# A two-layer decoder trunk in float32: weight matrices laid out on the host in column blocks

### Which function is being tuned?

```python
h = x
for i in range(2):
    a_in = rms_norm(h, attn_norm[i])
    if i == 0:   # proj = a_in @ fox_w_in, 2048 x (4*2048 + 16): q, k, v, gate, f_logit
        h = h + fox_attention(a_in, fox_w_in[0], fox_b_f[0], fox_qk_norm[0], fox_w_out[0])
    else:        # a_in @ diff_w_in, 2048 x 3*2048: q, k, v
        h = h + diff_attention(a_in, diff_w_in[0], diff_lambda[0], diff_subln[0], diff_w_out[0], rel_bias, lambda_init)
    # conv_ffn: g, u = split(h @ w_in); (gelu(conv(g)) * u) @ w_out
    h = h + conv_ffn(rms_norm(h, ffn_norm[i]), ffn_w_in[i], ffn_conv_w[i], ffn_conv_b[i], ffn_w_out[i])
return rms_norm(h, final_norm)
```

### What does the change do?

Every weight matrix is laid out anew on the host (`column_blocks`): first by blocks of 256 columns, in a block by partition, in a partition by chunk of rows. The chunks that a unit takes for one partition are then one piece of 4 x 256 numbers, 4 KB (3 KB where a unit has 3 chunks), the pieces of neighbouring partitions are 16 KB apart (44 KB in `ffn_w_out`), and a block of a matrix with 2048 rows is 2 MB in one piece. `load` picks a block by its number where it picked a column. The 16 columns of the forget gate become an input of their own, `fox_w_f`, ordered by partition, so that a partition reads 1 KB in one piece. Nothing else is changed: the same units in the same order, the same semaphores, the same work on all engines.

```diff
@@ the SP queue @@
-        def load(const, i, stride, weights, k0, nk, column):
+        def load(const, i, stride, weights, k0, nk, n):
             s = const % RING
             sp.wait_ge(lo_ready, const + i * stride + 1)
-            src = weights.rearrange("(k p) n -> p k n", p=P)
-            sp.dma_start(raw[:, s, 0:nk, :], src[:, k0:k0 + nk, bass.ds(column, BLOCK)]).then_inc(landed[s], 16)
+            src = weights[bass.ds(n, 1), :, k0:k0 + nk, :].rearrange("b p k c -> (b p) k c")
+            sp.dma_start(raw[:, s, 0:nk, :], src).then_inc(landed[s], 16)
...
-                for b, column in enumerate(first_columns):
-                    load_block(unit0 + b * UD, i, per, weights, D_SIZES, i * BLOCK + column)
+                for b, n in enumerate(first_blocks):
+                    load_block(unit0 + b * UD, i, per, weights, D_SIZES, i + n)
...
-        load_pairs(U_FOX, FOX_UNITS, fox_w_in[0], [0, D, 3 * D, 2 * D], True)
+        load_pairs(U_FOX, FOX_UNITS, fox_w_in, [0, PAIRS, 3 * PAIRS, 2 * PAIRS], True)
...
-                load_block(U_GU[layer] + UD, i, GU_UNITS, ffn_w_in[layer], D_SIZES, i * BLOCK + F)
+                load_block(U_GU[layer] + UD, i, GU_UNITS, ffn_w_in[layer], D_SIZES, i + FFN_BLOCKS)
...
@@ the ACT queue @@
-        act.dma_start(f_raw[:, :, :],
-                      fox_w_in[0].rearrange("(k p) n -> p k n", p=P)[:, :, 4 * D:4 * D + HEADS]).then_inc(misc_landed, 16)
+        act.dma_start(f_raw[:, :, :], fox_w_f).then_inc(misc_landed, 16)
...
@@ on the host @@
+def column_blocks(weights):
+    rows, columns = weights.shape
+    split = weights.reshape(rows // P, P, columns // BLOCK, BLOCK)
+    return np.ascontiguousarray(split.transpose(2, 1, 0, 3))
+
+def laid_out(inputs):
+    arrays = {name: np.asarray(a) for name, a in inputs.items()}
+    fox_w_in = arrays["fox_w_in"][0]
+    arrays["fox_w_in"] = column_blocks(fox_w_in[:, :4 * D])
+    arrays["fox_w_f"] = fox_w_in[:, 4 * D:].reshape(DC, P, HEADS).transpose(1, 0, 2)
+    for name in ("fox_w_out", "diff_w_in", "diff_w_out"):
+        arrays[name] = column_blocks(arrays[name][0])
+    for name in ("ffn_w_in", "ffn_w_out"):
+        arrays[name] = np.stack([column_blocks(w) for w in arrays[name]])
+    arrays["buckets"] = bucket_table()
+    return {name: np.ascontiguousarray(a) for name, a in arrays.items()}
```

More of the change, by code:

```diff
@@ L99, in bucket_table, with trunk @@
     return table
-def trunk(nc, x, attn_norm, ffn_norm, final_norm, fox_w_in, fox_b_f, fox_qk_norm, fox_w_out, diff_w_in, diff_lambda,
-          diff_subln, diff_w_out, rel_bias, ffn_w_in, ffn_conv_w, ffn_conv_b, ffn_w_out, buckets, out):
+def trunk(nc, x, attn_norm, ffn_norm, final_norm, fox_w_in, fox_w_f, fox_b_f, fox_qk_norm, fox_w_out, diff_w_in,
+          diff_lambda, diff_subln, diff_w_out, rel_bias, ffn_w_in, ffn_conv_w, ffn_conv_b, ffn_w_out, buckets, out):
     ctx = ExitStack()
@@ L302, in _, with load_block, load_pairs @@
         sp.wait_ge(rows_landed, 16 * 13)
-        def load(const, i, stride, weights, k0, nk, column):
+        def load(const, i, stride, weights, k0, nk, n):
             s = const % RING
             sp.wait_ge(lo_ready, const + i * stride + 1)
-            src = weights.rearrange("(k p) n -> p k n", p=P)
-            sp.dma_start(raw[:, s, 0:nk, :], src[:, k0:k0 + nk, bass.ds(column, BLOCK)]).then_inc(landed[s], 16)
-        def load_block(const, i, stride, weights, sizes, column):
+            src = weights[bass.ds(n, 1), :, k0:k0 + nk, :].rearrange("b p k c -> (b p) k c")
+            sp.dma_start(raw[:, s, 0:nk, :], src).then_inc(landed[s], 16)
+        def load_block(const, i, stride, weights, sizes, n):
             k = 0
             for j, nk in enumerate(sizes):
-                load(const + j, i, stride, weights, k, nk, column)
+                load(const + j, i, stride, weights, k, nk, n)
                 k += nk
-        def load_pairs(unit0, per, weights, first_columns, peeled):
+        def load_pairs(unit0, per, weights, first_blocks, peeled):
             def body(i):
-                for b, column in enumerate(first_columns):
-                    load_block(unit0 + b * UD, i, per, weights, D_SIZES, i * BLOCK + column)
+                for b, n in enumerate(first_blocks):
+                    load_block(unit0 + b * UD, i, per, weights, D_SIZES, i + n)
             if peeled:
@@ L324, in load_pairs @@
                 body(i)
-        load_pairs(U_FOX, FOX_UNITS, fox_w_in[0], [0, D, 3 * D, 2 * D], True)
-        load_pairs(U_FOX_OUT, UD, fox_w_out[0], [0], False)
+        load_pairs(U_FOX, FOX_UNITS, fox_w_in, [0, PAIRS, 3 * PAIRS, 2 * PAIRS], True)
+        load_pairs(U_FOX_OUT, UD, fox_w_out, [0], False)
         for layer in range(DEPTH):
             if layer == 1:
-                load_pairs(U_DIFF, DIFF_UNITS, diff_w_in[0], [0, D, 2 * D], False)
-                load_pairs(U_DIFF_OUT, UD, diff_w_out[0], [0], False)
+                load_pairs(U_DIFF, DIFF_UNITS, diff_w_in, [0, PAIRS, 2 * PAIRS], False)
+                load_pairs(U_DIFF_OUT, UD, diff_w_out, [0], False)
             with sp.Fori(0, FFN_BLOCKS) as i:
-                load_block(U_GU[layer], i, GU_UNITS, ffn_w_in[layer], D_SIZES, i * BLOCK)
-                load_block(U_GU[layer] + UD, i, GU_UNITS, ffn_w_in[layer], D_SIZES, i * BLOCK + F)
+                load_block(U_GU[layer], i, GU_UNITS, ffn_w_in[layer], D_SIZES, i)
+                load_block(U_GU[layer] + UD, i, GU_UNITS, ffn_w_in[layer], D_SIZES, i + FFN_BLOCKS)
             with sp.Fori(0, PAIRS) as i:
-                load_block(U_DOWN[layer], i, OUT_UNITS, ffn_w_out[layer], F_SIZES, i * BLOCK)
+                load_block(U_DOWN[layer], i, OUT_UNITS, ffn_w_out[layer], F_SIZES, i)
         sp.wait_ge(final_done, 1)
@@ L1386, in trunk @@
     ctx.close()
-_INS = ["x", "attn_norm", "ffn_norm", "final_norm", "fox_w_in", "fox_b_f", "fox_qk_norm", "fox_w_out", "diff_w_in",
+def column_blocks(weights):
[13 more added lines that the diff above has]
+    return {name: np.ascontiguousarray(a) for name, a in arrays.items()}
+_INS = ["x", "attn_norm", "ffn_norm", "final_norm", "fox_w_in", "fox_w_f", "fox_b_f", "fox_qk_norm", "fox_w_out", "diff_w_in",
         "diff_lambda", "diff_subln", "diff_w_out", "rel_bias", "ffn_w_in", "ffn_conv_w", "ffn_conv_b", "ffn_w_out"]
@@ L1398 @@
     arrays, args = {}, []
+    given = laid_out(inputs)
     for name in _INS + ["buckets"]:
-        a = bucket_table() if name == "buckets" else np.ascontiguousarray(inputs[name])
+        a = given[name]
         arrays[f"in_{name}_dram"] = a
```

### What did one profiled run look like?

One profiled execution on the slowest core, in us unless ns is written; L12 is line 12 of the kernel. 1 busy time (PEld: TensorE's weight loads), 2 busy tenths in 40 slices (PEclk: granted clock), 3 DMA queues, 4 the chain that ended last, 5 costly groups with the idle time before them and its releaser, 6 DMA issues.

```text
span 2633.3 us, 51385 instructions
## 1 busy us (share of the span) xinstructions
PE 2504.8 (95%) x20195; PEld 2466.3 (94%) x20195; DVE 1482.9 (56%) x1787; ACT 1134.7 (43%) x1462; POOL 11.7 (0%) x21
## 2 busy tenths in 40 slices
PE   6879977899999999999999999979999999999997
PEld 5768976889999999999999999979999999999997
DVE  5536644555656666665555566546666566654443
ACT  3334433444544444444444344434544444444443
POOL 1000000000000000000000000000000000000000
PEclk8889988999999999999999999989999999999998
DMA  6988898765655556655566555545655655565553
GB/s 155 89 104 155 159 93 103 140 146 167 184 180 181 182 180 186 184 182 185 185 187 188 165 171 166 169 124 173 187 181 181 181 182 182 178 189 180 185 181 126
DMA packets 435142, 435.39 MB, mean 165 GB/s; under 512 B 15781, under 2 KB 434062, under 8 KB 434574
## 3 DMA queue, kind: packets, MB, share of 16 engines
q1 hardware_dynamic: 431520, 431.02, 62.3%
q0 software_dynamic: 672, 2.12, 0.3%
q10 hardware_dynamic: 2894, 1.46, 0.2%
HBM read 432.42 MB, written 2.12 MB: 165 GB/s over the span
## 4 chain that ended last, share of the span: by engine, by line
PE 84%; DMA 9%; DVE 3%; ACT 2%; issue 1%; ACTq 0%; DVEq 0%; SPq 0%
PE acc_even L389 13%; PE acc_even L390 13%; PE acc_even L391 13%; PE acc_odd L389 12%; PE acc_odd L390 12%; PE acc_odd L391 12%; DMA raw<-in_fox_w_in_dram 9%; DVE w_lo L970 2%; PE acc_even L402 1%; PE acc_even L403 1%; PE acc_even L404 1%; ACT w_hi L729 1%; PE acc_odd L403 0%; PE acc_odd L402 0%; PE acc_odd L404 0%
## 5 line engine op out<-in xcount | busy, mean ns | idle before, releaser
L970 DVE TENSOR_TENSOR w_lo<-raw,w_hi 128x1024 fp32r<-128x1024 f32 (+1 forms) x832 | 998.9, 1204 | 1005.4 <-ACT w_hi L729 998.6
L729 ACT ACTIVATE w_hi<-raw 128x1024 fp32r<-128x1024 f32 (+1 forms) x832 | 863.8, 1041 | 1137.2 <-PE acc_odd L391 473.0
L389 PE MATMUL acc_even<-in_hi,w_hi 128*128 128x256 f32 x2176 | 631.7, 290 | 19.8 <-DVE w_lo L970 16.8
L390 PE MATMUL acc_even<-in_lo,w_hi 128*128 128x256 f32 x2176 | 624.6, 287 | 0.0
L391 PE MATMUL acc_even<-in_hi,w_lo 128*128 128x256 f32 x2176 | 624.3, 287 | 0.0
L389 PE MATMUL acc_odd<-in_hi,w_hi 128*128 128x256 f32 x1920 | 554.5, 289 | 0.6 <-DVE w_lo L970 0.6
L390 PE MATMUL acc_odd<-in_lo,w_hi 128*128 128x256 f32 x1920 | 547.0, 285 | 0.0
L391 PE MATMUL acc_odd<-in_hi,w_lo 128*128 128x256 f32 x1920 | 546.7, 285 | 0.0
L389 PEld LDWEIGHTS acc_even<-in_hi,w_hi 128*128 128x128 f32 x2176 | 427.2, 196 | 25.1 <-issue 11.3
L390 PEld LDWEIGHTS acc_even<-in_lo,w_hi 128*128 128x128 f32 x2176 | 427.1, 196 | 2.8 <-issue 2.8
L391 PEld LDWEIGHTS acc_even<-in_hi,w_lo 128*128 128x128 f32 x2176 | 426.6, 196 | 0.0
(11 more groups left out here) (169 smaller groups left out, 3107.5 us busy)
## 6 DMA issues: line engine op xcount, KB each, us to landing
raw<-in_ffn_w_in_dram SPq DMA_DIRECT2D x352, 512.0 KB, 4.4
raw<-in_fox_w_in_dram SPq DMA_DIRECT2D x128, 512.0 KB, 8.1
raw<-in_ffn_w_out_dram SPq DMA_DIRECT2D x128, 512.0 KB, 3.5
raw<-in_diff_w_in_dram SPq DMA_DIRECT2D x96, 512.0 KB, 3.6
raw<-in_ffn_w_out_dram SPq DMA_DIRECT2D x64, 384.0 KB, 3.2
raw<-in_fox_w_out_dram SPq DMA_DIRECT2D x32, 512.0 KB, 4.4
raw<-in_diff_w_out_dram SPq DMA_DIRECT2D x32, 512.0 KB, 4.3
x_rows<-in_x_dram SPq DMA_DIRECT2D x1, 2048.0 KB, 8.8
```

The lines of the kernel that those rows point to most:

```text
L389: pe.matmul(o, w_hi[:, s, kk, c], x_hi[:, k, :], start=(k == 0), stop=False)
L390: pe.matmul(o, w_hi[:, s, kk, c], x_lo[:, k, :], start=False, stop=False)
L729: act.activation(w_hi[:, s, 0:nk, :], raw[:, s, 0:nk, :], ACT.Copy).then_inc(hi_ready, 1)
L970: dve.tensor_tensor(w_lo[:, s, 0:nk, :], raw[:, s, 0:nk, :], w_hi[:, s, 0:nk, :].bitcast(F32), ALU.subtract).then_inc(lo_ready, 1)
```

### How fast was the old version?

| | us |
|---|---|
| median of 3 runs | 2629.84 (2629.8 to 2631.43) |
| the profiled execution: span from its first to its last instruction | 2633.3 |
| PE busy (share of the span) | 2504.8 (95%) |
| PE loading weights | 2466.3 (94%) |
| VectorE busy | 1482.9 (56%) |
| ScalarE busy | 1134.7 (43%) |
| packets of the SP queue, as a share of 16 DMA engines | 62.3% |

### What was expected?

PE was taken to bound the kernel, except for stalls on slow `fox_w_in` transfers in FoX. Winning 98.6 us there and 1.6 us at the start, 100.2 us off 2629.84, gave 2529.6 us, range 2522 to 2550.

### What happened to the run time?

New time over old: 0.9676, so faster.

The changed kernel takes 2542.03 us (median of 4, 2540.68 to 2545.39), the kernel before 2630.31 us beside it (4 runs, 2629.8 to 2631.43). The ratio is 0.9676 with a 95% interval of 0.9658 to 0.9694: 88 us less, where 100 were forecast (2529.6 us, with a range of 2522 to 2550).

The account below looks back on a forecast made before the run.

Parts of the forecast that it names:

- What bounds the kernel: Whole kernel: PE sets the pace, except where slow `fox_w_in` transfers stall FoX, landing in up to 21.7 us.
- the sum: Whole kernel: 98.6 us from FoX plus 1.6 us at the start, 100.2 us won, giving 2529.6 us.
- Descriptors: Weight loads on the SP queue: 4 KB pieces replace four of 1 KB; FoX landings of at most 3.5 to 4.4 us.
- The ring's 9 us: Four-slot weight ring: landings under some 9 us are hidden by PE, slower ones such as 21.7 us are not.
- FoX intervals: Seven intervals between `q_norm` writes: each falls to 53.9 us, the first keeping 1.7 us more; 98.6 us won.
- my own signs of being right: `fox_w_in` landings under 5 us, intervals of 54 us (first 55 to 56), clock 1.00 from second pair, feed-forward gaps 23.04 us.
- The argument that the clock comes back with the stalls: Slow FoX intervals: without stalls PE's clock returns, as in the 484 us of the feed-forward stage at 1.00.
- The start: First 76.7 us: the first weight split waits 1.65 us for its landing; 1.6 us won, the rest stays.
- The range: Whole kernel: 2522 to 2550 us, allowing for start, first interval, early clock and up to 20 us of landings over 9 us.
- Rival A: `fox_w_in` loads: slowness comes from place in memory or other traffic and stays; 2630 us, chance 0.05.
- Rival B: FoX loads: half of the slow stretches remain in other columns, 50 us; 2580 us, chance 0.05.
- rival C: Weight loads: power-of-two pitch of 16 KB between partitions slows every FoX pair, 130 us more; 2760 us, chance 0.03.

Follow-up runs that it names:

- The runs with one part alone: Against the kernel before: only `fox_w_in` and the forget gate's columns in blocks, 2542.95 us, ratio 0.9669; all matrices but `fox_w_in` in blocks, 2627.52 us, ratio 0.9999.
- the moved columns: Against the run with all but `fox_w_in` in blocks: each pair of heads reads columns 512 further on (gate 512 back); 2605.22 us, one run.

### Why was the prediction right, and by how much it wasn't?

**What bounds the kernel: right.** Slow transfers of `fox_w_in` in few intervals, PE everywhere else. The runs with one part alone give the gain to that matrix and nothing that can be seen to the rest, as the sum had it. The landings came to 3.9 us, inside the 3.5 to 4.4 that I had named.

**Why they become quick: not for the reason that the prediction put first.** It had the quick landings under "Descriptors", one piece of 4 KB in place of four of 1 KB, and named the odd rows of 32832 bytes only within a rival. It had itself read that other matrices land in 3.5 to 4.4 us in pieces of 1 KB. The runs settle it: pieces of 1 KB are as quick once the distance between rows is another (3.7 us with rows of 8192 numbers, 3.8 us in blocks). The change altered length and distance together, so the forecast didn't need to know which of the two mattered; that much of it is luck.

**The ring's 9 us: right as far as tested.** In the changed kernel ScalarE waits for no transfer in the seven intervals. The old rows of the second experiment (all but `fox_w_in` in blocks) have landings on both sides of 9 us. These are the transfers of its second interval (164.6 to 223.4 us) and of its seventh (482.9 to 536.8 us):

```profile
raw<-in_fox_w_in_dram SPq DMA_DIRECT2D x16, 512.0 KB, 10.3
...
raw<-in_fox_w_in_dram SPq DMA_DIRECT2D x15, 512.0 KB, 7.3
```

The interval with the median of 10.3 us took 58.8 us, with PE idle for 1.8; the one with 7.3 us took 53.9, with PE busy throughout. So the price begins between the two, as the estimate had it.

**FoX intervals: mechanism right, floor too low.** I took the best interval, 53.9 us, as the price of all. Three of seven cost 55.4 because of half clock after the scores, 4.3 us together. This stood in the trace of before: of its two fast intervals one had 54.4 us and 0.97 with PE busy throughout, and I counted its 0.5 us among what the change would win. The first interval cost 58.8 instead of the 55.6 that I had left for it, 3.2 us more. The wait for `c_col` was there, 2.0 us for the 1.7 that I took, and half clock behind it came on top:

```profile
PE score_ps L450 <- DVE c_col L1184: 2.0, 1, 2.0
```

The argument that the clock comes back with the stalls was right for the large losses (0.81 to 0.94, 0.86 to 0.97), and the comparison with the feed-forward stage was the step that failed: that stage has no scores in it. Of my own signs of being right two did not come, seven intervals of 54 us with the first at 55 to 56, and the clock at 1.00 from the second pair on.

**The start: about 1 us, hidden by the clock.** The first split of weights began at 15.32 us without waiting for its landing (17.79 before), yet the first `q_norm` came at 77.0 us, 1.9 later than the forecast's 75.1. Between 30 and 60 us the granted clock was 0.78 in place of 0.89. In the experiments with quick landings and an unchanged order the first `q_norm` lies anywhere from 75.6 to 79.1 us. The two of them whose clock from 30 to 60 us is 0.89, as it was before, are the soonest, at 75.6 and 75.8 us against 76.7. So 1 us of the 1.6 is there when the clock is the same, and the clock can take back more than that.

**The sum.** By spans: start 1.9, first interval 3.2, other intervals 4.3 us above the forecast; the end of FoX and the first output block took 43.7 us in place of 45.9, and all behind it 2031.7 in place of 2033.1, 3.6 below. Together 5.8 us: the span fell by 94.4 and not by 100.2. The other 6.6 us of the miss (12.4 in all) are not in the program's stages. The profiled execution of the kernel before had a span 3 us over the median time of its runs, while that of the changed kernel lies 3.1 us under its own (2538.9 against 2542.03). Subtracting the excess of one profiled execution from a median was the second thing wrong (the last 0.5 us is the median of before, 2630.31 in place of 2629.84), the more so since the slow transfers vary: the medians of the old kernel in the other sets are 2609 to 2630 us, while every layout with quick landings gave 2540 to 2546.

**The range held partly by luck.** Of its upper end, 2550, 20 us stood for occasional landings over 9 us, and there were none: the longest landing of `fox_w_in` in the changed kernel took 6.9 us. What filled it were two things that it didn't name, half clock behind the scores and the distance between one profiled span and a median.

**Rival A** (the slowness stays) is refuted by the change itself. Of its reasons, other traffic is refuted by the moved columns, where the slow intervals went with the columns. Where the matrix lies in memory was not tried by itself: no run moved it with its old rows unchanged. A grain of the rival holds: the median of the old kernel differs from set to set by 20 us. The Trainium skill (DMA: Bandwidth & Descriptors, Specifications) has 512 bytes as the least transfer for line rate, which I had set against the change. The runs agree as far as they go: 1 KB pieces are as good as 4 KB ones, 2542.2 against 2542.03 us. The rule doesn't speak of the distance between the pieces, by which the old rows differ from the quick ones. So the forecast came true and the rule did too.

**Rival B** (half of it stays) and **rival C** (a power of two between partitions is slow) did not come. A distance of 16 KB landed in 3.9 us and one of 32 KB in 3.7. What had made me name C, in the Trainium skill (DMA: Bandwidth & Descriptors, Latency and other measured facts), begins at 512 KB, and no run here is near that.

**What stays open.** Why 32832 bytes between rows, and of eight pairs just the two whose columns are 4 KB apart. Distances of 32768, 33024 and 33088 bytes with the same 1 KB pieces, a constant shift and a moving one were all fast. By these runs it is neither the length of the pieces nor the alignment nor the closeness to a power of two alone. Each of these layouts also changes the size of the matrix, and with it perhaps its place in memory, which no run held fixed. What in the memory makes the difference can't be read from a trace. 16448 bytes with 4 KB pieces was fast too, but changes two things at once.

### What carries over to other kernels?

When one matrix of several lands slowly with the same pieces, compare the distances between rows before the piece length: here dropping 16 columns from 8208 is worth as much as laying out all six matrices anew, and rows that are 48 or 64 numbers longer than the old ones do as well. Look at the landing time by column block and not at its median, and at what the ring can hide: here landings of 7.3 us cost nothing and landings of 10.3 us did. As the floor of a repeated stretch take the mean of its undisturbed instances with their clock, not the best one.

### What did the runs show that I had not expected?

With pieces of the same length, another distance between rows changes the landing of 512 KB from 3.7 to 21.7 us, for a quarter of the columns, and 64 bytes less or 192 more undo it. Four times fewer descriptors changed neither the landing time nor the DMA engines' share (56.0 and 56.5%).

PE's clock falls although PE is not idle: behind the float32 matmuls of the scores it was granted 0.53 for 3.6 us, in every second pair of the changed kernel and behind other pairs in two other layouts, and such an interval is 1.4 to 1.5 us longer. With a unit of projection between the two halves of the scores it stayed at 1.00 in the one run that was profiled.
